# The sign change of the rope factors, placed behind the fourth value projection in DVE's order

### What is the reference?

```python
mod_lat = (silu(c) @ w_ada + b_ada)            # shift1, scale1, gate1, shift2, scale2, gate2
h = rmsnorm(x, g1) * (1.0 + sc1) + sh1
q, k, v, u = split_proj(h @ w_in)

def rotate(x, cos, sin):
    half = x.shape[-1] // 2
    x1, x2 = x[..., :half], x[..., half:]
    return jnp.concatenate([x1 * cos - x2 * sin, x2 * cos + x1 * sin], axis=-1)

q = apply_axial_rope(rmsnorm(heads(q, 12), q_g), tabs)
k = apply_axial_rope(rmsnorm(heads(k, 4), k_g), tabs)
x = x + gt1 * (concat([latent_attention(q, k, v, kc, vc), fourier_mix(u, w_f)]) @ w_out)
x = x + gt2 * sq_relu_mlp(rmsnorm(x, g2) * (1.0 + sc2) + sh2, w1, w2)
```

### What was edited?

The tensor_scalar that flips the sign is added to DVE's order later: in the loop of the value projections, in the turn t == 3, behind the fourth projection and ahead of the evictions of tile 5's transposes. Its operands are the same, and so are all loads and their order in the queues.

```diff
@@ -323,7 +323,6 @@
             x_load(t)
         dma('sp', qkg, qkg_d[:, :, :], 'c_qkg', writes=['qkg'])
         swn = qkg.rearrange("p (b c) (a f d) -> p b c a f d", b=2, a=2, f=2)[:, :, 1, :, 0, :]
-        S.add('dve', lambda e: e.tensor_scalar(out=swn, in0=swn, scalar1=-1.0, scalar2=None, op0=ALU.mult), writes=['qkg'])
         S.add('dve', lambda e: e.memset(STP, 0.0), writes=['sT'])
         S.add('act', lambda e: e.activation(out=STP[:, :, 0:2], in_=ccol_t.rearrange("p (k r) -> p k r", r=2), func=AF.Silu),
               reads=['ccol'], writes=['sT'])
@@ -474,6 +473,8 @@
 
         for t in range(NT):
             vbank[t] = project(t, 4)
+            if t == 3:
+                S.add('dve', lambda e: e.tensor_scalar(out=swn, in0=swn, scalar1=-1.0, scalar2=None, op0=ALU.mult), writes=['qkg'])
             if t + 2 < NT:
                 x_flip_pe(t + 2)
                 x_flip_ev(t + 2)
```

### Where does the old version spend its time?

How to read it: one execution, slowest core, us unless ns; L and a number is a source line. 1 busy time by engine, 2 the same in 40 slices (tenths; PEclk the granted TensorE clock), 3 DMA queues, 4 the chain that set the end, 5 groups by cost and what they waited for, 6 DMA issues and landing times.

```text
span 1704.5 us, 27990 instructions; the slowest of 8 cores (1696.0 to 1704.5 us)
## 1 busy us (share of the span) xinstructions
PE 1571.7 (92%) x9252; PEld 784.1 (46%) x9252; DVE 721.5 (42%) x1138; ACT 566.8 (33%) x942; POOL 419.4 (25%) x238
## 2 busy tenths in 40 slices
PE   0179999999999999999999999999999999999996
PEld 0035344445766666444444444444444444444442
DVE  0057687775232222466133333333333333333236
ACT  1036155335888887005311111111111111111232
POOL 1001035432100010030404422443134422442130
PEclk9979999999999999999999999999999999999998
DMA  7999988647956698646344366354645365445704
GB/s 142 155 247 280 164 136 154 101 74 109 180 105 104 122 174 134 164 60 90 59 65 76 56 94 93 56 80 70 99 62 84 54 99 79 71 63 86 124 37 161
DMA packets 90685, 185.82 MB, mean 109 GB/s; under 512 B 3888, under 2 KB 63024, under 8 KB 86832
## 3 DMA queue, kind: packets, MB, share of 16 engines
q0 software_dynamic: 78640, 142.65, 54.1%
q1 hardware_dynamic: 11904, 41.39, 7.4%
HBM read 318.28 MB, written 8.39 MB: 192 GB/s over the span
## 4 chain that ended last, share of the span: by engine, by line
PE 75%; DMA 9%; DVE 9%; issue 3%; ACT 2%; POOL 1%; DVEq 0%; POOLq 0%; SPq 0%; ACTq 0%
PE psum L283 74%; DMA arena<-w_ada 5%; DVE arena L290 4%; DVE arena L641 2%; DMA arena<-qkg 2%; DMA arena<-x_own 1%; PE psum L287 1%; DMA arena<-w 1%; DVE arena L296 1%; POOL arena L290 1%; DVE arena L431 1%; ACT arena L643 0%; ACT arena L645 0%; ACT arena L428 0%; DVEq L127 0%
## 5 line engine op out<-in xcount | busy, mean ns | idle before, releaser
L283 PE MATMUL psum<-arena 128*128 128x512 bf16 (+5 forms) x8572 | 1539.1, 347 | 103.4 <-DMA arena<-w_ada 50.6
L283 PEld LDWEIGHTS psum<-arena 128*128 128x128 bf16 (+3 forms) x8572 | 743.7, 99 | 868.2 <-issue 158.6
L290 DVE TENSOR_TENSOR arena<-psum,arena 128x512 f32<-128x512 f32 (+2 forms) x602 | 408.9, 715 | 636.1 <-PE psum L283 594.0
L290 POOL TENSOR_TENSOR arena<-arena 128x2048 bf16<-128x2048 bf16 (+1 forms) x104 | 312.0, 3014 | 345.9 <-DMA arena<-w 243.2
L1086 ACT ACTIVATE arena<-psum 128x512 f32<-128x512 f32 x128 | 75.3, 588 | 660.7 <-PE psum L283 660.7
L844 ACT ACTIVATE arena<-psum 128x768 bf16<-128x768 f32 x288 | 226.4, 810 | 42.9 <-PE psum L283 35.6
L280 POOL DMA_DIRECT2D arena<-w_ada x48 | 35.1, 733 | 387.5 <-PE psum L283 341.4
L290 DVE TENSOR_TENSOR arena<-arena 128x256 f32<-128x256 f32 (+3 forms) x163 | 104.5, 641 | 28.4 <-ACT arena L1153 10.8
L391 ACT ACTIVATE arena<-arena 128x2048 bf16<-128x2048 f32 x26 | 49.6, 1909 | 181.5 <-DVE arena L290 99.0
L280 POOL DMA_DIRECT2D arena<-w x24 | 25.4, 1057 | 284.2 <-PE psum L283 255.2
L1088 ACT ACTIVATE arena<-arena 128x512 bf16<-128x512 f32 x128 | 80.6, 630 | 12.3 <-ACT arena L1086 0.7
(11 more groups left out here) (44 smaller groups left out, 261.6 us busy)
## 6 DMA issues: line engine op xcount, KB each, us to landing
arena<-w_ada POOLq DMA_DIRECT2D x48, 1024.0 KB, 14.0
arena<-w POOLq DMA_DIRECT2D x24, 2048.0 KB, 17.0
arena<-x_own SPq DMA_DIRECT2D x16, 1024.0 KB, 17.8
arena<-w_in POOLq DMA_DIRECT2D x7, 2048.0 KB, 20.1
arena<-w POOLq DMA_DIRECT2D x8, 1536.0 KB, 13.3
arena<-x_oth SPq DMA_DIRECT2D x8, 1024.0 KB, 13.0
out<-arena SPq DMA_DIRECT2D x16, 512.0 KB, 3.0
arena<-w_out POOLq DMA_DIRECT2D x3, 2048.0 KB, 18.8
```

The lines of the kernel that those rows point to most:

```text
L283: S.add('pe', lambda e, o_=out, l=lhsT, r=rhs, a=start, b=stop, kw=kw: e.matmul(o_, lhsT=l, rhs=r, start=a, stop=b, **kw), reads=reads, wr ...
L290: S.add(eng, lambda e, o_=out, a=in0, b=in1, op=op: e.tensor_tensor(out=o_, in0=a, in1=b, op=op), reads=reads, writes=writes)
```

### How fast was the old version?

| | us |
|---|---|
| median of 3 runs | 1705.59 (1704.03 to 1711.31) |
| profiled execution, own time | 1706.0 |
| its span, slowest core | 1704.5 (cores 1696.0 to 1704.5) |
| PE busy | 1571.7 (92%) |
| DVE busy | 721.5 (42%) |
| ACT busy | 566.8 (33%) |
| POOL busy | 419.4 (25%) |

### What was expected?

The prediction took transfers to bound the first 92 us. Filling the DMA engines' idle stretch gives 6.2 us, plus 0.4 for thin issue after it: 1705.6 - 6.6 = 1699.0 us, range 1694.0 to 1704.0.

### Faster or slower?

Change in run time: -0.43%.

The change made the kernel faster by 0.43%: the ratio to the kernel before is 0.9957 (95% interval 0.9947 to 0.9968). The medians of 17 runs each are 1701.32 us (from 1698.76) and 1707.25 us (from 1703.15) for the kernel before on the same chip; the ratio leaves disturbed executions out, the highest times of both kernels. Of 1707.25 us the ratio takes off 0.0043 x 1707.25 = 7.3 us (5.5 to 9.0). The slowest core of the profiled execution spans 1697.3 us, where it was 1704.5; the mean over the eight cores went from 1700.5 to 1693.2.

The account below looks back on a forecast made before the run.

Parts of the forecast that it names:

- What bounds the start: First 92 us: transfers bound; TensorE has only 7.80 us of busy time from 40 to 92, waiting for w_ada pieces.
- the idle stretch: From 33 to 40 us, DMA engines nearly idle: 7.0 us, of which 0.12 was used, gives 6.2 us gained.
- the thin issue after it: First 2 us after 38.33, when issues go out one by one: 0.4 us more gained.
- The shift should hold to the end: Behind 91.47 us all is chained to what came before, so the whole gain of 6.6 us should last.
- The way to the other side: Earlier w_in and refills slow x_own and qkg, first tiles come late: gain lost, 1706 us, or 1709 with another wait.

### Why was the prediction right?

The main cause of the gain of 7.3 us (ratio 0.9957, 0.9947 to 0.9968) is that the DMA engines no longer stand still around 33 to 40 us. The first 90 us of the kernel are nearly all the time to bring in 8 MB of w_ada, 2 MB of w_in and two tiles of x; the products of the last piece of w_ada end them. In the kernel before, DVE's first instruction waited until 33.84 us for qkg, the last of the early small loads. The memset of sT, Silu, the products and the refills of w_ada hung behind it, and by the time the first refill left, at 38.33, everything in flight had landed. The DMA share from 33 to 40 us was 0.09 as a mean over the cores and is 1.03 with the change.

- **What bounds the start.** The prediction took it to be the transfers, not DVE or TensorE. That held: with the first refill held back to 34.8 us, w_in behind it, and the first products left early, the share in that stretch fell from 1.06 to 0.46, the last piece's products came at 84.2 us and not at 80.0, and the ratio was 0.9981 (0.9972 to 0.9990). It was 0.9951 (0.9938 to 0.9964) on the same chip for the kernel with only the sign change put behind the memsets, which has no gap.
- **The wait is what the change removes, not the instruction's place.** Put directly behind the memsets, with DVE still waiting 32.13 us for qkg, the sign change gave 0.9951; left first on DVE, with only qkg loaded ahead of x_own, it gave 0.9956. In its new place it takes 0.22 us, followed by 0.72 us of idle DVE.
- **The size.** The sum had 6.2 us for the idle stretch and 0.4 us for the thin issue after it, 6.6 together (1699.0 us from 1705.6). At the last piece the measured shift is 8.4 us, and at the end 7.3 us. So the term was too small by about 2 us: it was read between 33 and 40 us, on one core, and the gap is wider on both sides and longer on others. With the missing share added up in windows of 1 us from 28 to 46, the DMA engines stand idle for 8.1 us in the kernel before as a mean over the cores (7.0 to 9.8; 7.0 on the core that the sum used) and for 0.2 with the change, so about 8 us went. The 0.4 us overlaps the 7 us already counted, up to 40 us; that core has about as much idle time left in the next us (a share of 0.62). The rule of one us of idle time for one of delay holds only roughly: with the refill held back to 34.8 us the same sum gives 5.2 us, against 0.2 in the kernel without a gap, for a last piece 4.2 us later. That the forecast of 6.6 came so close to 7.3 is partly luck, a gap taken too small and a loss further on that was taken as nothing.
- **"The shift should hold to the end."** Not quite: 9.3 us at the first key unit have become 7.5 at attention, and from there the shift holds to the end. TensorE's wait for a w_ada piece in the key units grew from 1.7 to 3.3 us in the mean. On core 3 the piece was issued at 255.20 and its products began at 267.58, 12.4 us later; with the change it was 243.43 and 257.61, 14.2 us. Behind the longer waits TensorE also runs at a lower granted clock for a while: on core 3 the 20 products of the piece took 5.38 us where they took 3.96. The wait alone makes 1.6 of the 1.8 us given back, so with the lower clock there is more lost than given back, and the account does not close. Why the piece takes longer was not tried.
- **The way to the other side** (w_in issued 20 us earlier slows x_own and qkg, and the gain is lost there) did not come true, and the slowing itself did not either. As means over the cores qkg took 28.7 us to land where it took 28.4, and the x_own tiles 22.8 us where they took 23.0. What takes longer is w_in itself, 36.2 us from issue to landing and before 22.8; on the slowest core it lands at about 55 us, and the projections that read it start only behind the last piece of w_ada. Even a late tile would have had room: on the slowest core both were normalised by 36.3 us and are needed by TensorE only at 76. The Trainium skill ("DMA: Bandwidth & Descriptors", section "Issuing engines are not separate DMA queues") says that transfers of all issuing engines run on the same 16 DMA engines and interleave. The small loads at the start agree: 8 KB issued by SP took 11.3 us while POOL's pieces were in flight. The landing times of qkg and x_own show no slowing by the earlier w_in.

How much of the 22 us by which the refill leaves earlier is worth anything was also shown: with the first refill held back to 24.4 us, the last piece's products came at 80.2 us, with the refill at 16.4 at 80.0. Only the part in which nothing else was in flight counted. And the early first products bring nothing of their own: with qkg loaded ahead of x_own they came at 24.1 us and not at 14.6, and the last piece's at 80.1.

### What carries over to other kernels?

A small instruction at the head of an engine's order that waits for a late load holds up all that stands behind it; ask not what it costs (0.23 us here) but what is issued at the end of the chain behind it. Where transfers bound a stretch, as here, the worth of issuing a load earlier is about the idle time of the DMA engines that it fills, and not the time by which it is issued earlier. It is to be read from the DMA share in narrow windows that reach past both ends of the gap, on all cores. The cure can be any of three: the instruction behind the ones that feed the loads, its operand loaded earlier, or the instruction moved far back.

### What did the runs show of the hardware?

Small loads land late while three large ones are in flight. The list of DMA issues of the kernel before, from the start to 33 us (issuing queue, count, KB each, median us from issue to landing), has:

```profile
arena<-qkg SPq DMA_DIRECT2D x1, 256.0 KB, 28.0
arena<-bcol SPq DMA_DIRECT2D x1, 48.0 KB, 3.8
...
arena<-g1col SPq DMA_DIRECT2D x1, 8.0 KB, 3.5
arena<-g2col SPq DMA_DIRECT2D x1, 8.0 KB, 11.3
arena<-fold SPq DMA_DIRECT2D x1, 9.0 KB, 14.3
```

Two loads of 8 KB, issued at 2.43 and 2.90 us, took 3.5 and 11.3 us, and one of 9 KB, issued at 3.37, took 14.3, while the w_ada pieces that POOL issued at 2.27 to 4.4 us were in flight. Moved ahead of the x_own tiles, the 256 KB of qkg, with nothing but such small loads ahead of it on its queue, still took 18.4 us:

```profile
arena<-qkg SPq DMA_DIRECT2D x1, 256.0 KB, 18.4
```

To be ahead on its own queue is not enough for this operand. Whether it would land early when issued ahead of the large transfers of POOL too was not tried.
